# Context states as split-half products over two channel tiles at once

## The diff under test

`state(j)`, one call for each of 8 channel tiles, becomes `states_of(p)`, one for each of 4 pairs, after tiles 5, 7, 9 and 13. A product now has 256 moving columns (two channel tiles) in fp32r, and there are three for each token tile and direction. ScalarE and VectorE write the high and low halves of b (each of its two groups once) and of weighted x (each channel tile once). `states_of` stands before `turn` where `state` stood behind it. The result of a pair fills the whole bank and is copied out once. Other edits give the new tensors their place in SBUF and renumber the semaphores `operand_high` and `operand_low`.

```diff
             if v < 2:
                 pe.wait_ge((bias_copied, rows_read)[v], 1)
+                if v == 1:
+                    pe.wait_ge(own_turned, KD - 1)
...
+        OPERANDS = [("b", 0), *(("xw", j) for j in range(4)), ("b", 1), *(("xw", j) for j in range(4, KD))]
...
-                def state(j):
-                    pe.wait_ge(xw_ready, 2 * j + 2)
-                    pe.wait_ge(b_taken, 8)
-                    if j:
-                        pe.wait_ge(state_read, j)
+                def states_of(p):
+                    pe.wait_ge(operand_low, operand_step("xw", 2 * p + 1))
+                    if p:
+                        pe.wait_ge(state_read, p)
+                    b = p // 2
                     for d in range(2):
+                        out = ps[:, M[2], 2 * P * d:2 * P * (d + 1)].rearrange("p (j n) -> p j n", j=2)
                         tiles = range(1 - d, NCTX - d)
                         for t in tiles:
-                            mm = pe.matmul(ps[:, M[2], P * d:P * (d + 1)], b_tok[:, j // 4, d, t], xw[:, j % 2, t],
-                                           start=t == tiles[0], stop=t == tiles[-1])
+                            pe.matmul(out, b_hi[b][:, d, t], xw_hi[:, :, t], start=t == tiles[0], stop=False)
+                            pe.matmul(out, b_lo[:, b, d, t], xw_hi[:, :, t], start=False, stop=False)
+                            mm = pe.matmul(out, b_hi[b][:, d, t], xw_lo[:, :, t], start=False, stop=t == tiles[-1])
                     mm.then_inc(state_full, 1)
...
+                    if n in (5, 7, 9):
+                        states_of((n - 5) // 2)
                     if n >= 5:
                         turn(n - 1)
-                    if n >= 5:
-                        state(n - 5)
...
-                    if m in (0, 1):
-                        state(5 + m)
                     if m == 1:
                         turn(NALL - 1)
                     if m == 3:
-                        state(7)
+                        states_of(3)
...
+                def operand_high_part(kind, i):          # ScalarE
+                    raw_part, hi, lo = operand_parts(kind, i)
+                    if kind == "b":
+                        act.wait_ge(b_taken, 4 * i + 4)
+                    else:
+                        act.wait_ge(xw_ready, 2 * i + 2)
+                    act.activation(hi, raw_part, ACT.Identity).then_inc(operand_high, 1)
...
+                    if n == 5:
+                        operand_high_part("b", 0)
+                        operand_high_part("xw", 0)
+                    if 5 <= n < NALL + 1:
+                        operand_high_part("xw", n - 4)
+                    if n == 7:
+                        operand_high_part("b", 1)
+                    if n == NALL + 2:
+                        operand_high_part("xw", KD - 1)
                     if n - 1 < NALL and n != 4:
                         silu(n - 1)
...
+                def operand_low_part(kind, i):           # VectorE
+                    raw_part, hi, lo = operand_parts(kind, i)
+                    dve.wait_ge(operand_high, operand_step(kind, i))
+                    dve.tensor_tensor(lo, raw_part, hi.bitcast(F32), ALU.subtract).then_inc(operand_low, 1)
...
                 def weigh_x(j):
                     dve.wait_ge(turned, j + 3)
                     if j >= 2:
-                        dve.wait_ge(state_full, j - 1)
+                        dve.wait_ge(state_full, j // 2)
...
+                    if n == 5:
+                        operand_low_part("b", 0)
+                        operand_low_part("xw", 0)
                     if n - 1 < NALL and n not in (3, 4, 5):
                         taps(n - 1)
+                    if 5 <= n < NALL + 1:
+                        operand_low_part("xw", n - 4)
+                    if n == 7:
+                        operand_low_part("b", 1)
+                    if n == NALL + 2:
+                        operand_low_part("xw", KD - 1)
```

More of the change, by code:

```diff
@@ L117, in build_program @@
         w_ctx, grow_e = sb("w_ctx", [P, NCTX, SH]), sb("decay_ctx", [P, 2, NCTX, SH])
-        cross, ff_t = sb("cross", [P, 2, OWN]), sb("ff_t", [P, 2, OWN])
-        sq_ring, sq_total, root2 = sb("sq_ring", [P, 2, OWN]), sb("sq_total", [P, OWN]), sb("root2", [P, OWN])
-        wdt, wdt_s = sb("wdt", [P, KD, 32]), sb("wdt_s", [P, KD, 2, 32], F32R)
+        with ExitStack() as s0:
+            cross, ff_t = sb("cross", [P, 2, OWN], F32, s0), sb("ff_t", [P, 2, OWN], F32, s0)
+            sq_ring, sq_total, root2 = (sb("sq_ring", [P, 2, OWN], F32, s0), sb("sq_total", [P, OWN], F32, s0),
+                                        sb("root2", [P, OWN], F32, s0))
+            wdt, wdt_s = sb("wdt", [P, KD, 32], F32, s0), sb("wdt_s", [P, KD, 2, 32], F32R, s0)
+        with ExitStack() as s0:
+            b_hi1 = sb("b_hi1", [P, 2, NCTX, P], F32R, s0)
+        pad_7 = sb("pad_7", [P, 2152])
         with ExitStack() as s1:
@@ L127, in build_program @@
             with ExitStack() as s0:
[L128 to L131, removed]
+                with ExitStack() as s00:
+                    pad = sb("pad_0", [P, 2 * NCTX * P], F32, s00)
+                    dt_in, dt_u, dt_l, dt_e = (sb("dt_" + n, [P, 9, 32], F32, s00) for n in ("in", "u", "l", "e"))
+                with ExitStack() as s00:
+                    xw, pad = sb("xw", [P, 2, NCTX, P], F32, s00), sb("pad_8", [P, 2 * NCTX * P], F32, s00)
+                    b_tok = sb("b_tok", [P, SG, 2, NCTX, P], F32, s00)
+                xw_lo, xw_hi = sb("xw_lo", [P, 2, NCTX, P], F32R, s0), sb("xw_hi", [P, 2, NCTX, P], F32R, s0)
+                b_lo = sb("b_lo", [P, SG, 2, NCTX, P], F32R, s0)
                 xh = sb("xh", [P, 2, KD, HALO], F32R, s0)
                 root_r = sb("root_r", [P, REST], F32, s0)
-                dt_raw, halves_sum = sb("dt_raw", [64, TX], F32, s0), sb("halves_sum", [64, 32], F32, s0)
+                with ExitStack() as s00:
+                    b_hi0 = sb("b_hi0", [P, 2, NCTX, P], F32R, s00)
+                dt_raw, xin_last = sb("dt_raw", [64, TX], F32, s0), sb("xin_last", [P, TX], F32, s0)
+                halves_sum = sb("halves_sum", [64, 32], F32, s0)
                 onehot, table, rel_b = (sb("onehot_sb", [NBUCKET + 1, 512], F32, s0), sb("bias_table", [NBUCKET + 1, HEADS], F32, s0),
                                         sb("rel_b", [NBUCKET, HEADS], F32, s0))
-                ac_row, xin_last = sb("ac_row", [SH, 2, OWN], F32, s0), sb("xin_last", [P, TX], F32, s0)
+                ac_row = sb("ac_row", [SH, 2, OWN], F32, s0)
+        b_hi = (b_hi0, b_hi1)
         bias_row = onehot[0:HEADS]
@@ L255, in bank_free @@
                 pe.wait_ge((bias_copied, rows_read)[v], 1)
+                if v == 1:
+                    pe.wait_ge(own_turned, KD - 1)
             elif v == THREE + 2:
-                pe.wait_ge(state_read, KD)
+                pe.wait_ge(state_read, KD // 2)
             else:
@@ L305, in half_part, with operand_step, operand_parts @@
             return 1 - t, slice(HALF * t, HALF * t + HALF), other[:]
+        OPERANDS = [("b", 0), *(("xw", j) for j in range(4)), ("b", 1), *(("xw", j) for j in range(4, KD))]
+        def operand_step(*operand):
+            return OPERANDS.index(operand) + 1
+        def operand_parts(kind, i):
+            return (b_tok[:, i], b_hi[i][:], b_lo[:, i]) if kind == "b" else (xw[:, i % 2], xw_hi[:, i % 2], xw_lo[:, i % 2])
         with nc.Block() as block:
@@ L706, in _ @@
                     if n in PAIRED:
-                        pe.wait_ge(operand_low, 1)
+                        pe.wait_ge(operand_low, len(OPERANDS) + 1)
                     for k in range(KD):
@@ L753, in late_operand @@
                     if kind == "c":
-                        pe.wait_ge(operand_low, 1 + k + 1)
+                        pe.wait_ge(operand_low, len(OPERANDS) + 1 + k + 1)
                     elif kind == "out":
@@ L914, in keep_own, with keep_states @@
                                    ACT.Identity).then_inc(own_turned, 1)
-                def keep_state(j):
-                    act.wait_ge(state_full, j + 1)
-                    act.activation(states[:, :, P * j:P * j + P], ps[:, M[2], 0:2 * P].rearrange("p (d n) -> p d n", d=2),
+                def keep_states(p):
+                    act.wait_ge(state_full, p + 1)
+                    act.activation(states[:, :, 2 * P * p:2 * P * (p + 1)], ps[:, M[2]].rearrange("p (d n) -> p d n", d=2),
                                    ACT.Identity).then_inc(state_read, 1)
+                def operand_high_part(kind, i):
[5 more added lines that the diff above has]
+                    act.activation(hi, raw_part, ACT.Identity).then_inc(operand_high, 1)
                 middle_tap(0)
@@ L956, in _ @@
                         keep_own(KD - 1)
-                    if 6 <= n <= NALL + 2:
-                        keep_state(n - 6)
+                    if n in (6, 8, 10):
+                        keep_states((n - 6) // 2)
```

(12 more changed lines are left out.)

## What the kernel has to compute

```python
xbc = jax.nn.silu(conv)                      # centred conv over 3 positions
xs, bm, cm = jnp.split(xbc, [SSD_INNER, SSD_INNER + SSD_GROUPS * SSD_STATE], axis=-1)
...
xdt = (x.astype(jnp.float32) * dt[..., None]).reshape(b, nc, L, g, j, p)
decay_to_end = jnp.exp(acum[:, :, -1:] - acum)
states = jnp.einsum('bclgn,bclgj,bclgjp->bcgjpn', bc, decay_to_end, xdt)
```

## Where the time went without the edit

| | |
|---|---|
| median of 3 runs | 536.15 us (535.78 to 537.87) |
| the profiled execution, its own time | 536.06 us |
| its span on the slowest core (core 5) | 534.5 us |
| spans of the 8 cores | 532.3 to 534.5 us |
| granted TensorE clock of the cores | 0.997 to 1.0 |
| TensorE (PE) busy | 522.0 us, 98% of the span |
| VectorE (DVE) busy | 342.4 us, 64% |
| ScalarE (ACT) busy | 276.3 us, 52% |
| chain that ended last: PE's share | 92% |

### One profiled run, no edit

How to read it: one execution, slowest core, us unless ns; L and a number is a source line. 1 busy time by engine, 2 the same in 40 slices (tenths; PEclk the granted TensorE clock), 3 DMA queues, 4 the chain that set the end, 5 groups by cost and what they waited for, 6 DMA issues and landing times.

```text
span 534.5 us, 10913 instructions; the slowest of 8 cores (532.3 to 534.5 us)
## 1 busy us (share of the span) xinstructions
PE 522.0 (98%) x3670; PEld 498.3 (93%) x3670; DVE 342.4 (64%) x587; ACT 276.3 (52%) x491; POOL 73.8 (14%) x86
## 2 busy tenths in 40 slices
PE   6899999999999999999999999999999999999997
PEld 4789999999999999988979988999999999999996
DVE  3777698345555116678876556776379888766664
ACT  4856425312223056661938883453357777655551
POOL 0000000000000000000000013454154555400000
PEclk9999999999999999999999999999999999999999
DMA  8970113105006337867758841668688787877870
GB/s 198 295 240 4 40 44 118 42 12 147 1 2 170 147 118 199 233 202 255 216 163 252 250 154 63 204 203 279 199 251 257 248 251 252 232 259 224 254 218 14
DMA packets 29090, 92.33 MB, mean 173 GB/s; under 512 B 4291, under 2 KB 7939, under 8 KB 28652
## 3 DMA queue, kind: packets, MB, share of 16 engines
q1 hardware_dynamic: 28140, 87.26, 52.9%
q10 hardware_dynamic: 896, 4.37, 3.3%
HBM read 90.85 MB, written 2.86 MB: 175 GB/s over the span
## 4 chain that ended last, share of the span: by engine, by line
PE 92%; DMA 2%; DVE 2%; SPq 1%; ACT 1%; issue 1%; POOL 0%; DVEq 0%; ACTq 0%; POOLq 0%
PE ps L400 22%; PE ps L389 21%; PE ps L402 9%; PE ps L393 8%; PE ps L394 8%; PE ps L395 8%; PE ps L456 4%; DMA stage<-in_x_T 2%; PE ps L440 1%; PE ps L583 1%; PE ps L557 1%; PE ps L603 1%; PE ps L598 1%; PE ps L569 1%; PE ps L623 1%
## 5 line engine op out<-in xcount | busy, mean ns | idle before, releaser
L1137 DVE TENSOR_TENSOR w_lo<-w_raw,w_hi 128x1024 fp32r<-128x1024 f32 x98 | 120.6, 1231 | 35.4 <-ACT w_hi L828 35.2
L828 ACT ACTIVATE w_hi<-w_raw 128x1024 fp32r<-128x1024 f32 x98 | 103.0, 1053 | 54.7 <-PE ps L395 30.3
L389 PEld LDWEIGHTS ps<-xo,w_raw 128*128 128x128 f32 x480 | 70.6, 189 | 3.3 <-issue 3.1
L389 PE MATMUL ps<-xo,w_raw 128*128 128x172 f32 (+1 forms) x480 | 73.4, 310 | 0.0
L400 PE MATMUL ps<-hg,w_hi 128*128 128x344 f32 x256 | 69.7, 355 | 0.6 <-DVE ff_t L1357 0.6
L400 PE MATMUL ps<-hidden,w_hi 128*128 128x344 f32 x256 | 69.2, 353 | 0.0
L402 PE MATMUL ps<-hg,w_lo 128*128 128x172 f32 x256 | 61.9, 242 | 0.0
L402 PE MATMUL ps<-hidden,w_lo 128*128 128x172 f32 x256 | 61.9, 242 | 0.0
L393 PE MATMUL ps<-xr,w_hi 128*128 128x300 f32 x160 | 48.5, 303 | 2.1 <-DVE xr L1203 2.1
L400 PEld LDWEIGHTS ps<-hg,w_hi 128*128 128x128 f32 x256 | 48.1, 188 | 1.0 <-issue 1.0
L402 PEld LDWEIGHTS ps<-hg,w_lo 128*128 128x128 f32 x256 | 49.0, 191 | 0.0
(11 more groups left out here) (266 smaller groups left out, 953.7 us busy)
## 6 DMA issues: line engine op xcount, KB each, us to landing
w_raw<-in_w_tiles SPq DMA_DIRECT2D x144, 512.0 KB, 4.8
decay<-s_ac_rows ACTq DMA_DIRECT2D x4, 516.0 KB, 7.5
s_bias_rows<-s_bias_row ACTq DMA_DIRECT2D x1, 2048.0 KB
stage<-in_x_T SPq DMA_DIRECT2D x3, 514.0 KB, 8.2
xin_more<-in_x_T SPq DMA_DIRECT2D x3, 514.0 KB, 11.4
grown<-s_ac_pairs SPq DMA_DIRECT2D x2, 688.0 KB, 11.1
w_mix_sb<-in_w_mix SPq DMA_DIRECT2D x1, 1032.0 KB, 11.2
bias<-s_bias_rows SPq DMA_DIRECT2D x1, 1026.0 KB, 8.0
```

The lines of the kernel that those rows point to most:

```text
L389: return pe.matmul(out, w_raw[:, n % NRAW, k], x, start=first, stop=last)
L828: act.activation(w_hi[:, m % NPART], w_raw[:, n % NRAW], ACT.Identity).then_inc(w_high, 1)
L1137: dve.tensor_tensor(w_lo[:, s], w_raw[:, n % NRAW], w_hi[:, s].bitcast(F32), ALU.subtract).then_inc(w_low, 1)
```

## A guess before measuring

TensorE, busy for 98% of the span, was taken as the bound. Four pairs at 16.8 us in place of 21.4 us of old calls should give back likeliest 4.6 us, for 531.8 us, between 530.5 and 534.4.

## On the chip

Faster: a run takes 0.94% less time than it did.

The kernel takes 531.16 us (median; 530.97 to 531.36), against 535.96 us before in the same comparison. The ratio is 0.9906, with a 95% interval of 0.9883 to 0.9929: 4.8 us faster, and faster by over 0.5%. In some executions of a kernel the cores of one die show a lower granted clock and the time is much longer (one took 602.17 us with four cores at 0.84 to 0.88); medians, ratios and mean spans here leave these out.

The account below looks back on a forecast made before the run.

Parts of the forecast that it names:

- TensorE's price of the state products: State products on TensorE: four pairs cost 16.1 to 18.0 us against 21.4 us before, giving back 3.4 to 5.3 us.
- the eight old calls: State products before the change, on TensorE: 2.68 us each, 21.4 us together, 112 ns for each of 24 passes.
- one product of 256 columns: New fp32r state product on TensorE: 117 ns, scaled from 137 ns for 300 columns; allowed range 112 to 125 ns.
- The prediction's own sum: Whole kernel: TensorE gets back 4.6 us at the states, and later stages should pass the gain on.
- the short wait: TensorE at the first pair of channel tiles: no wait or a short one expected, with about 1 us left.
- the likeliest figure of 4.6: State products on TensorE: likeliest time given back, 4.6 us, within 3.4 to 5.3 us.
- the split work: High and low halves on ScalarE and VectorE: 1.9 and 2.2 us per group of b, mostly fitting in idle time.
- the one tight place: First pair: VectorE finishes its halves at about 100.5 us, TensorE arrives at 101.45, about 1 us left.
- The strongest way to a slower kernel: VectorE's fixed order delays evacuations and taps; TensorE waits over a microsecond at several tiles, 538 us; slower given 0.05.

## Looking back

### Why the prediction was right, and where a term was off

The forecast was 531.8 us, in a range of 530.5 to 534.4; the measured time is 531.16 us.

The main cause is TensorE's price of the state products. The prediction said that TensorE is the bound and that the eight old calls cost 21.4 us; the trace after has four pairs of 17.5 us in all, and the stage from the bias product to the gate transposition is 4.09 us shorter on every core. With the same placement and pairing, but plain fp32 products, the pairs cost 20.96 us, the stage was only 0.5 us shorter than before, as much as the pairs had become cheaper, and the kernel took 535.01 us. With two thirds of the new products left out, the stage fell by another 11.55 us, 120 ns for each of the 96 products. So the price of the products explains the stage, and neither the placement nor the fewer hand-overs do.

The term that was mis-sized is one product of 256 columns. The prediction scaled the 137 ns of 300 columns in proportion, to 117 ns and 4.2 us a pair; measured were 120 ns and 4.32 us for the later pairs, inside the 112 to 125 ns that it allowed. The first pair took 4.52 us, as its first product, which stands right behind the bias product, added 0.32 us instead of 0.12. The four pairs came to 17.5 us and not 16.8, so the states gave back 4.0 us and not 4.6. The transposition that had stood behind the bias product fell from 0.91 to 0.77 us, which brings it to 4.1, the 4.09 of the stage. A product's price does not fall in proportion to its columns: cut to 128 columns it still took 112 ns.

The gain of the whole kernel, 4.8 us, is 0.7 us more than the stage shows. Most of that lies in how far the slowest core is behind the others: the span of the mean core fell by 4.3 us (533.2 us over 13 executions of the kernel before, 528.9 over 4 of the changed one), that of the slowest core by 4.8 (534.4 to 529.6 us). In the profiled execution of the kernel before, one core reached the bias product at 100.4 us and the others at 98.3 to 99.7, ahead of the first new product. Why the slowest core is closer to the others after the change isn't shown. The interval of the ratio, 3.8 to 6.3 us of gain, holds the 4.09 us.

That the forecast came within 0.7 us is in part luck. The prediction's own sum, 4.6 us off the 536.15 us of before, gives about 531.5; the forecast stands 0.3 us above it without a term of its own, unless it is the short wait that the prediction allowed, and no such wait came. The stage gave 0.5 us less than the likeliest figure of 4.6, and the 0.7 us beyond the stage, which the prediction did not have, made up for it.

On the split work, the writing of high and low halves that was added on ScalarE and VectorE, the prediction was right: it named the first pair as the one tight place, with about 1 us to spare, and the trace has 1.2 us. Elsewhere this work is hidden: TensorE has no wait on another engine in the stage. With the low halves written twice, about 11 us more on VectorE, TensorE waited only at the first pair, for 3.7 us. But the wait cost more than its length: the kernel took 537.68 us, 6.5 us above the changed one. On the slowest core the granted clock was 0.52 behind the wait and products took 213 ns instead of 120, which added 2.3 us to the 3.7. The strongest way to a slower kernel that the prediction named was waits of over a microsecond at several tiles, at 538 us; in this run one wait of 3.7 us was enough to come to about that time.

The prediction did not say that the pairing is a condition of the gain. With the same split halves, one channel tile at a time, the first pair cost 8.2 us instead of 5.4 for the two old calls, and the stage was 10.8 us longer than before.

### What to carry to other kernels

Whether three split-half products pay against one fp32 product depends on the columns that each streams behind one load of weights. With 256 columns they cost 3 x 120 ns here, against 2 x 216 ns for the two passes of the fp32 product; with 128 columns 3 x 112 ns against 2 x 112 ns. Work moved to idle engines was free here up to the moment at which TensorE needed it, so look for the one place where the margin is smallest; in the run with the low halves written twice a wait there cost its length, 3.7 us, and 1.4 to 2.4 us of slow products behind it. When cores reach a stage at different times, measure a stage between two fixed instructions on one core rather than by the span of the slowest.

### What the runs showed of the hardware

- At a granted clock of 1.00 and each with its own load of weights, an fp32r product of 128 columns took 112 ns, one of 256 columns 120 ns and one of 300 columns 137 ns.
- After TensorE had stood still for 3.7 us, in the run with the low halves written twice, the granted clock was 0.52 on the slowest core, about 1.2 GHz, and products of 256 columns took 213 ns; 5.2 us after the restart it was 1.00 again. The Trainium skill, "TensorE: Matmul & The Clock Gate", section "Part 1: The HAM clock gate (the "warmup" mystery)", tells of two levels, 1.2 GHz after idleness and 2.4 GHz after sustained work; the trace agrees, though a product took 1.8 times as long and not twice.
